# Inverse of the delta rule: 16x16 diagonal blocks solved on VectorE instead of four doubling levels, the last level on 64x64 quarters

## What was changed

The four levels for blocks of 1 to 8 go. In their place GpSimd keeps the 16x16 diagonal blocks of `LT`, VectorE packs them into `diag`, TensorE spreads row k of each block over the block's partitions with 15 selecting matmuls, and VectorE solves all 128 blocks with 15 pairs of operations on `solved`, interleaved with four units of the attention; `expand` writes the blocks back to 128x128. Two masked levels (16 and 32) follow as before, and the last level works on 64x64 quarters without a mask. Six of the 16 attention units are issued ahead of the loop, which has 12 turns. `split_mix` and `mix_lo` are made per chunk in the recurrence, in place of once in the loop.

```diff
+BLOCK = 16
+BLOCKS = P // BLOCK
+MASKED = 2 * T
+JOINS = 3 * T
+AHEAD = 6
...
+    for k in range(BLOCK - 1):
+        levels[:, (4 + k) * P:(5 + k) * P] = (part // BLOCK == free // BLOCK) & (part % BLOCK == k)
+    for n, b in enumerate((BLOCK, 2 * BLOCK)):
...
-            sp.dma_start(levels, a["levels"].rearrange("p (n c) -> p n c", n=9)).then_inc(sig("levels_loaded"), 16)
+            sp.dma_start(levels, a["levels"][:, 0:4 * P].rearrange("p (n c) -> p n c", n=4)).then_inc(sig("levels_loaded"), 16)
+            sp.wait_ge(sig("hT_lo_ready"), 2)
+            sp.dma_start(same_row, a["levels"][:, 4 * P:].rearrange("p (n c) -> p n c", n=BLOCK - 1)).then_inc(sig("same_row_loaded"), 16)
...
+            def keep_diagonal(t):
+
+                pool.wait_ge(sig("LT_ready"), t + 1)
+                if t >= 2:
+                    pool.wait_ge(sig("diag_ready"), t - 1)
+                nc.gpsimd.tensor_tensor(blocks(step_L[:, t % 2]), blocks(LT[:, t]), spread(repeat(in_block, HA), BLOCK), ALU.mult).then_inc(sig("diagonal_kept"), 1)
+
             def step(i):
 
                 n, t = i // T, i % T
-                if n == 0:
-                    pool.wait_ge(sig("chunks_ready"), t + 1)
-                if 2 <= i < T + 2:
-                    pool.wait_ge(sig("joined"), i - 1)
-                elif i >= 2:
-                    pool.wait_ge(sig("cross_done"), i - 1 - T)
+                if i < 2:
+                    pool.wait_ge(sig("diag_ready"), T)
+                else:
+                    pool.wait_ge(sig("cross_done"), i - 1)
...
+            def copy_turned(n):
+
+                act.wait_ge(sig("turned"), n + 1)
+                dst = inverse if n < T else inverseT
+                A.activation(dst[:, n % T], heads(4 + n % 2), ACT.Copy).then_inc(sig("turned_read"), 1)
...
+            for j in range(AHEAD):
+                b_of(j)
+            split_out(1)
+            copy_turned(0)
+            copy_turned(1)
+            for i in range(JOINS):
+                if i + 2 < T:
+                    copy_turned(i + 2)
+                copy_cross(i)
+                if 2 <= i < MASKED + 2:
+                    copy_turned(i - 2 + T)
+                b_of(AHEAD + i)
+                if i == 10:
+                    split_out(0)
+            b_of(AHEAD + JOINS)
+            split_mix(0)
...
-            def turn_step(t):
-
-                pe.wait_ge(sig("step_ready"), t + 1)
-                if t == 0:
-                    pe.wait_ge(sig("LT_ready"), T - 1)
-                    pe.wait_ge(sig("decay_row_ready"), T - 1)
-                if t >= 2:
-                    pe.wait_ge(sig("inverse_step"), t - 1)
+            def select_rows():
+
+                pe.wait_ge(sig("diag_ready"), T)
+                pe.wait_ge(sig("same_row_loaded"), 16)
+                pe.wait_ge(sig("LT_ready"), T)
+                pe.wait_ge(sig("decay_row_ready"), T)
+                for k in range(BLOCK - 1):
+                    M.matmul(selected_rows(k), same_row[:, k, :], diag[:, :, k + 1:BLOCK], start=True, stop=True, skip_group_check=True).then_inc(sig("selected"), 1)
...
+            def turn(n):
+
+                if n < T:
+                    pe.wait_ge(sig("inverseT_first"), n + 1)
+                else:
+                    pe.wait_ge(sig("inverse_step"), n - T + 1)
+                if n >= 2:
+                    pe.wait_ge(sig("turned_read"), n - 1)
+                src = inverseT if n < T else inverse
                 for h in range(HA):
-                    ins = M.transpose(bank[2 + t % 2][:, h * P:(h + 1) * P], step_L[:, t % 2, h, :], ident)
-                ins.then_inc(sig("joined"), 1)
-
-            def turn_inverse(i):
-
-                pe.wait_ge(sig("inverse_step"), i + 1)
-                if i >= 2:
-                    pe.wait_ge(sig("inverseT_step"), i - 1)
+                    ins = M.transpose(bank[4 + n % 2][:, h * P:(h + 1) * P], src[:, n % T, h, :], ident)
+                ins.then_inc(sig("turned"), 1)
...
+                    if i < MASKED:
+                        ins = M.matmul(bank[0][:, h * P:(h + 1) * P], step_L[:, i % 2, h, :], inverse[:, t, h, :], start=True, stop=True, skip_group_check=True)
+                    else:
+                        ins = M.matmul(bank[0][64:128, h * 64:(h + 1) * 64], LT[0:64, t, h, 64:128], inverse[0:64, t, h, 0:64], start=True, stop=True, skip_group_check=True)
                 ins.then_inc(sig("cross_done"), 1)
...
-            for i in range(T, 7 * T):
-                j = i - T
-                cross_of(i)
...
-                if i > T:
-                    join(nc, pe, m, i - 1, cross, inverseT)
-                if i - 2 < 6 * T:
-                    turn_inverse(i - 2)
...
+            select_rows()
+            for j in range(AHEAD):
+                b_of(j)
+            turn(0)
+            turn(1)
+            for i in range(JOINS):
+                if i + 2 < T:
+                    turn(i + 2)
+                cross_of(i)
+                b_of(AHEAD + i)
+                if i:
+                    join(nc, pe, m, i - 1, cross, inverseT)
+                if 2 <= i < MASKED + 2:
+                    turn(i - 2 + T)
+            join(nc, pe, m, JOINS - 1, cross, inverseT)
+            b_of(AHEAD + JOINS)
...
+            def diagonal_of(t):
+
+                dve.wait_ge(sig("diagonal_kept"), t + 1)
+                V.tensor_reduce(diag[:, HA * t:HA * (t + 1), :], step_L[:, t % 2].rearrange("p h (g c) -> p h c g", g=BLOCKS), AX, ALU.add).then_inc(sig("diag_ready"), 1)
...
+            def solve(k):
+
+                rest_of_row = solved[:, :, k + 1:BLOCK]
+                part = product[:, :, 0:BLOCK - 1 - k]
+                dve.wait_ge(sig("selected"), k + 1)
+                chain.link(V.tensor_tensor(part, solved[:, :, k:k + 1].broadcast_to([P, T * HA, BLOCK - 1 - k]), selected_rows(k), ALU.mult))
+                chain.link(V.tensor_tensor(rest_of_row, rest_of_row, part, ALU.subtract))
+
+            def expand(t):
+
+                V.tensor_tensor(blocks(inverseT[:, t]), solved[:, HA * t:HA * (t + 1), :].unsqueeze(2).broadcast_to([P, HA, BLOCKS, BLOCK]), spread(repeat(in_block, HA), BLOCK), ALU.mult).then_inc(sig("inverseT_first"), 1)
...
+            for j in range(HB):
+                logits_of(j)
+                for k in range(4 * j, min(4 * j + 4, BLOCK - 1)):
+                    solve(k)
+                probs_of(j)
+            for j in range(HB, AHEAD):
+                expand(2 * (j - HB))
+                logits_of(j)
+                expand(2 * (j - HB) + 1)
+                probs_of(j)
+            for i in range(JOINS):
+                j = AHEAD + i
                 if j < N_B:
                     logits_of(j)
-                if i > T:
+                if i:
                     step(i - 1)
                 if j < N_B:
                     probs_of(j)
                 if 3 <= j < N_B + 3 and (j - 3) % HB == HB - 1:
                     gate_b((j - 3) // HB)
-                if j in (N_B + 1, N_B + 3):
-                    n = (j - N_B) // 2
-                    dve.wait_ge(sig("w_out_hi_ready"), n + 1)
-                    V.tensor_tensor(w_out_lo[:, 2 * n:2 * n + 2, :], w_out[:, 2 + 2 * n:4 + 2 * n, :], w_out_hi[:, 2 * n:2 * n + 2, :].bitcast(F32), ALU.subtract).then_inc(sig("w_out_lo_ready"), 1)
-                if j == N_B + 5:
-                    dve.wait_ge(sig("mix_hi_ready"), 1)
-                    V.tensor_tensor(mix_lo, z_b, mix_hi.bitcast(F32), ALU.subtract).then_inc(sig("mix_lo_ready"), 1)
+                if i == 3:
+                    w_out_lo_of(1)
+                if i == JOINS - 1:
+                    w_out_lo_of(0)
+            step(JOINS - 1)
+            gate_b(T - 1)
...
             copy_u(0)
             copy_u(1)
             delta_state(0)
+            mix_lo_of(0)
```

More of the change, by code:

```diff
@@ L56 @@
 BUCKETS = 32
+BLOCK = 16
[3 more added lines that the diff above has]
+AHEAD = 6
+SELECT_AT = {0: (2, 0), 1: (2, 240), 12: (2, 464), 2: (3, 0), 3: (3, 208), 8: (3, 400), 4: (4, 0), 5: (4, 176), 6: (4, 336),
+             13: (4, 480), 7: (5, 0), 9: (5, 128), 10: (5, 224), 11: (5, 304), 14: (5, 368)}
 GROUPS2 = (3208, 0, 512, 1024, 1536, 2696, 2056)
@@ L104, in constants @@
     put("poolinv", np.concatenate([1.0 / np.minimum(t + 1, w) for w in (2, 4, 8, 16)])[None, :], 64)
[L105 to L109, removed]
+    levels = np.zeros((P, (4 + BLOCK - 1) * P), np.float32)
+    levels[:, 2 * P:3 * P] = part + free == P - 1
+    levels[:, 3 * P:4 * P] = np.where(part <= free, 0.0, NEG)
+    for k in range(BLOCK - 1):
+        levels[:, (4 + k) * P:(5 + k) * P] = (part // BLOCK == free // BLOCK) & (part % BLOCK == k)
+    for n, b in enumerate((BLOCK, 2 * BLOCK)):
         same = part // (2 * b) == free // (2 * b)
@@ L2247, in second_block @@
     inverse, inverseT = mid.take(T, HA, P), mid.take(T, HA, P)
+    same_row = Place(ring, 3 * 4096, 4 * 4096).take(BLOCK - 1, P)
     mid = Place(ring, 3 * 4096, 4 * 4096)
@@ L2262, in second_block @@
```

(175 more changed lines are left out.)

## The program it belongs to

```python
lmat = jnp.where(strict, jnp.einsum('bhnik,bhnjk->bhnij', kb, k) * decay, 0.0)
eye = jnp.eye(CHUNK, dtype=jnp.float32)
tmat = lax.linalg.triangular_solve(lmat + eye, jnp.broadcast_to(eye, lmat.shape),
                                   left_side=True, lower=True, unit_diagonal=True)
u = jnp.einsum('bhnij,bhnjd->bhnid', tmat, vb)
w = jnp.einsum('bhnij,bhnjd->bhnid', tmat, kb * jnp.exp(gc)[..., None])
```

## The kernel as it stood

| what | value |
|---|---|
| time, median of 3 executions | 1862.23 us (1860.16 to 1863.07) |
| span of the profiled execution | 1858.4 us |
| TensorE (PE) busy in the span | 1779.9 us (96%) |
| VectorE (DVE) busy in the span | 1524.3 us (82%) |
| mean granted clock of TensorE | 0.980 of full speed |
| chunk stage, 1670 to 1694 us of the span | PE busy 17.12, DVE busy 20.62 of 24.00 us |
| inverse stage, first 44 us (1694 to 1738) | PE busy 43.46, DVE busy 28.27 us |
| from 1789 us to the end | PE busy 59.95 of 69.00 us, clock 0.94 |

### Its profile

One profiled execution on the slowest core, in us unless ns is written; L12 is line 12 of the kernel. 1 busy time (PEld: TensorE's weight loads), 2 busy tenths in 40 slices (PEclk: granted clock), 3 DMA queues, 4 the chain that ended last, 5 costly groups with the idle time before them and its releaser, 6 DMA issues. The chain is left out here.

```text
span 1858.4 us, 24982 instructions
## 1 busy us (share of the span) xinstructions
PE 1779.9 (96%) x8541; PEld 1403.1 (76%) x8542; DVE 1524.3 (82%) x1704; ACT 1146.6 (62%) x1223; POOL 251.3 (14%) x199
## 2 busy tenths in 40 slices
PE   6988979999999999999999999999999799998998
PEld 3555457888888888888888888888885468878996
DVE  5466668999999999999999999999998467897652
ACT  5353326777777777777777777777764554436531
POOL 0140410000100100010010010001045000105410
PEclk9998969999999999999999999999999899999999
DMA  6022839999999999999999999999997422201001
GB/s 209 28 92 104 325 114 367 403 381 384 389 367 385 392 378 378 390 387 372 386 387 373 382 389 379 377 391 385 376 359 273 136 73 81 91 23 69 1 24 46
DMA packets 104312, 503.95 MB, mean 271 GB/s; under 512 B 18865, under 2 KB 36510, under 8 KB 53986
## 3 DMA queue, kind: packets, MB, share of 16 engines
q1 hardware_dynamic: 97202, 477.56, 67.0%
q0 software_dynamic: 7056, 25.69, 3.9%
HBM read 480.66 MB, written 22.55 MB: 271 GB/s over the span
## 5 line engine op out<-in xcount | busy, mean ns | idle before, releaser
L1761 DVE TENSOR_TENSOR part<-ring,part 128x2048 fp32r<-128x2048 f32 x258 | 585.0, 2290 | 34.8 <-ACT part L1461 34.7
L1461 ACT ACTIVATE part<-ring 128x2048 fp32r<-128x2048 f32 x256 | 486.3, 1920 | 133.9 <-PE bank L1614 75.4
L1591 PE MATMUL bank<-part,xT_hi 128*128 128x512 f32 x1536 | 392.9, 398 | 0.0
L1591 PEld LDWEIGHTS bank<-part,xT_hi 128*128 128x128 f32 x1536 | 284.1, 188 | 59.1
L1461 ACT ACTIVATE part<-rest 128x2048 fp32r<-128x2048 f32 x124 | 238.2, 1922 | 106.9 <-PE bank L1591 81.1
L1761 DVE TENSOR_TENSOR part<-rest,part 128x2048 fp32r<-128x2048 f32 x124 | 281.7, 2297 | 1.4 <-ACT part L1461 1.4
L1625 PE MATMUL bank<-part,actT_hi 128*128 128x512 f32 x1024 | 276.9, 392 | 0.8 <-DVE part L1761 0.5
L1918 POOL DMA_INDIRECT rest<-h_rows,rest x33 | 82.7, 2505 | 1031.3 <-PE bank L1574 1015.0
L1625 PEld LDWEIGHTS bank<-part,actT_hi 128*128 128x128 f32 x1024 | 189.8, 188 | 39.1 <-issue 0.9
L1591 PE MATMUL bank<-part,xT_lo 128*128 128x512 f32 x768 | 205.6, 389 | 0.0
L1591 PEld LDWEIGHTS bank<-part,xT_lo 128*128 128x128 f32 x768 | 144.2, 188 | 30.7
(11 more groups left out here) (506 smaller groups left out, 2552.2 us busy)
## 6 DMA issues: line engine op xcount, KB each, us to landing
ring<-in_w_gate_up SPq DMA_DIRECT2D x194, 1024.0 KB, 7.7
ring<-in_w_down SPq DMA_DIRECT2D x66, 1024.0 KB, 6.8
rest<-in_w_gate_up SPq DMA_DIRECT2D x62, 1024.0 KB, 8.3
rest<-in_w_down SPq DMA_DIRECT2D x62, 1024.0 KB, 7.3
expert_rows<-rest SPq DMA_DIRECT2D x31, 512.0 KB, 8.4
ring<-in_w_in SPq DMA_DIRECT2D x14, 1024.0 KB, 5.2
rest<-in_w_ada SPq DMA_DIRECT2D x8, 1536.0 KB, 6.5
ring<-in_w_out SPq DMA_DIRECT2D x16, 512.0 KB, 6.1
```

The costliest lines, as they stand in the source:

```text
L1461: nc.scalar.activation(hi[part(i, c)], raw(i, c), ACT.Copy).then_inc(sig("hi_ready"), counts)
L1591: ins = nc.tensor.matmul(bank[g][:], rows[:, c, :], w[:, g * 512:(g + 1) * 512], start=first, stop=last, skip_group_check=True)
L1761: V.tensor_tensor(lo[part(i, c)], raw(i, c), hi[part(i, c)].bitcast(F32), ALU.subtract).then_inc(sig("lo_ready"), counts)
```

## Measured

The kernel now needs 0.71% more time.

The change made the kernel slower: 1874.68 us (median of 4 executions, 1872.55 to 1876.18) against 1861.78 us before (4 executions beside it), a ratio of 1.0071 with a 95% interval of 1.0058 to 1.0083, or about 13 us. The profiled execution spans 1873.4 us against 1858.4; TensorE is busy in 1765.4 us instead of 1779.9, VectorE in 1531.8 instead of 1524.3.

A forecast was written before the change was run, and what follows sets the result against it. TensorE was taken as the limit of the inverse stage. 30 us off it, less 14 of idle time, 1.5 of packing and 3 for moved splits and gate, left some 11 us less: 1851 us, 1842 to 1861 at 8 in 10.

The forecast's parts named there:

- its idle time ahead of the first cross: Ahead of the first cross: TensorE has only six light attention units, so about 14 us of the saving become idle time.
- chunk stage, with the packing: In the chunk stage, which leans on VectorE: packing the diagonals adds about 1.5 us.
- from `uw` to the end: Behind the inverse stage: splits moved into the recurrence and the last attention gate add about 3 us.
- outside the starved stretch ahead of the loop TensorE would stay the limit: In the inverse stage: TensorE is the limit, busy in 43.46 of 44.00 us; idle time counted only before the first cross.
- the stretch ahead of the first cross: Before the first cross: about 9.5 us of solve, 5 of attention, some 6 of expanding, logits and copies; 20-odd us.
- The price of the solve's 30 linked operations: In the solve: a serial chain of 30 small VectorE operations takes about 9.5 us.
- the work taken off TensorE: In the inverse stage: fewer or smaller crosses, joins and transposes, less about 4 us of selecting matmuls, free about 30 us.
- the clock: In the starved stretch: TensorE falls to half clock, one part of the slower case ending near 1868 us; slower 0.11.
- The way to a slower kernel: Linked operations cost twice, TensorE falls to half clock when starved, moved splits delay recurrence chunks: near 1868 us; slower 0.11.
- the smaller terms: Packing adds about 1.5 us to the chunk stage; splits in the recurrence and the last attention gate about 3.

The follow-up runs named there:

- the repaired kernel: The changed kernel with ScalarE's exp and copies ahead of the transposed-inverse copy, and first logits, solve and `w_out` split moved earlier: 1857.35 us, ratio 0.9988.

## Afterwards

### Why the prediction was wrong

It said 1851 us, about 11 less; it was 13 more. Its sum took 30 us of work off TensorE, gave 14 back as idle time ahead of the loop, and added 1.5 for packing and 3 behind the inverse stage. Against this stand the windows of the two profiled executions, from the first product of the chunk stage (on VectorE) to the end; `uw` is the first use of the inverses:

| term | forecast, us | measured, us |
|---|---|---|
| TensorE's busy time, from the chunk stage's last product for `AT` to `uw` | -30 | -14.8 (82.0 to 67.2) |
| its idle time ahead of the first cross | +14 | +16.0 (3.2 to 19.2) |
| its idle time in the loop behind it | 0 | +11.9 (0.7 to 12.6) |
| chunk stage, with the packing | +1.5 | +0.7 (16.3 to 17.0) |
| from `uw` to the end | +3 | -0.5 (81.7 to 81.2) |
| sum | -11.5 | +13.3 |

**Wrong, and the main cause of the loss: that outside the starved stretch ahead of the loop TensorE would stay the limit.** The sum let idle time arise only there. In fact the loop of 12 turns took 63.4 us with TensorE busy in 50.9: it waited 12.5 us for VectorE's results in the attention units. The change had moved ScalarE's exp behind the copy of a transposed inverse, whose transposes TensorE issues at the very end of the turn. An idle ScalarE then held a ready exp, and the probabilities came late for the next turn. With those two statements swapped, and nothing else, the loop took 53.4 us, TensorE's waits fell to 4.9, and the ratio of the kernel's time to that of the kernel before fell from 1.0071 to 1.0020, about 9.5 us. With VectorE's order changed instead, the waits stayed and the kernel was slower (1.0111). A loop in which TensorE had been busy 79.6 of 80.3 us had hidden such an order; with TensorE busy a third less, the order of the other engines set the pace. The prediction added up work and did not follow the order of ScalarE's statements in the diff.

**Wrong in size: the stretch ahead of the first cross.** It was counted as 9.5 us of solve, 5 of attention and 6 of expanding, logits and copies, 20-odd us in all. From the last product for `AT` to the first cross it took 35.5 us, where 5.6 stood before. TensorE's idle time in it stayed near the forecast all the same, since it was busy in 16.3 us of it, where the sum left some 6. The price of the solve's 30 linked operations was about right (10.2 us). Two waits were missing. The selecting matmuls were counted as TensorE's work only, but the first logits are queued behind all of them and the solve behind the logits, so VectorE stood idle for 6.4 us. And the split of `w_out`, 1.9 us on ScalarE, stands ahead of the first copies. With the logits and the split moved forward the stretch took 29.1 us and the kernel's ratio fell to 1.0048, about 4.3 us. With this and ScalarE's order together it stood at 0.9988 (0.9978 to 0.9998), so the two together account for the whole loss. Leaving out the solve's operations alone, in the changed kernel, shortened the start by 7.9 us and the time by about 6.3, the loop being 1.4 longer.

**Wrong in size, and what kept the repaired kernel from the forecast gain: the work taken off TensorE.** Counted in groups the 30 us were right: crosses, joins and transposes cost 67.4 us before (25.8, 21.1, 4.2, 14.4 and 1.9) and 31.6 in the changed kernel (9.3, 2.7, 8.5, 2.6 and 8.5), and the selecting matmuls put 5.6 back, so 30 us went. But the time that TensorE was busy fell by 14.8 only. The attention's groups, with the same products, rose by 6.7 us (`b_logits` 11.5 to 13.9, `b_weigh` 11.5 to 13.5, `b_turn` 7.0 to 9.0, `b_values` 4.2 to 4.5), six of their units now standing in a stretch with a granted clock of 0.65. The rest is overlap: TensorE's groups add up to 101.6 us in 82.0 us of busy time before, and to 78.1 in 67.2 after, so a group taken out of the full loop freed less than its own time. With both orders put right, TensorE's idle time was 14 us above that of the kernel before, which is what the sum had allowed, but its busy time only 15.8 us below. How much of this is the clock and how much the lost overlap was not separated.

**Half right: the clock.** The way to a slower kernel named a fall to half clock in the starved stretch; it came (0.65 on average there). Its cost is an estimate from rows: the last group of transposes ahead of the first cross took 1.08 us where one takes 0.60 at full clock, and the first cross 1.91 instead of 1.06, about 1.3 us. The first two groups of transposes ran at half clock as well, but the copies behind them waited for the split of `w_out` anyway. The selecting matmuls also ran below full clock at first, and what they would have taken at full clock stays open.

**About right in sum, not in place: the smaller terms.** For packing the diagonals 1.5 us were forecast; the chunk stage grew by 0.7, and the last two packings, 1.9 us, fell into the start. Three us were set aside for the splits moved into the recurrence and the last attention gate. From the start of `uw` to the end the kernel took 81.2 us against 81.7: the splits cost nothing there. The gate did cost, but ahead of it: TensorE waited 2.1 us for it before `uw`, and one half of the `w_out` split stood in VectorE's queue ahead of the gate:

```profile
1788.95 2.28 DVE L3369 TENSOR_TENSOR w_out_lo<-ring,w_out_hi 128x2048 fp32r<-128x2048 f32 x1
...
1791.48 0.68 DVE L3364 TENSOR_TENSOR rest<-bank,rest 128x512 f32<-128x512 f32 x1
...
1792.21 0.49 PE L3031 MATMUL bank<-ring 128*128 128x128 f32 x2 [2.08 <-DVE rest L3364]
```

What stays open is how short the start can be made. That part of it is serial by nature is argued from the timeline; the shortest that a run showed with the solve in it is 29.1 us.

### What to carry to other kernels

When a change takes work off the engine that bounds a loop, the saving is only as large as the distance to the next limit, and that limit can be the order of statements on an engine that is mostly idle: for every engine, ask of each statement what the one ahead of it waits for. A copy that waits for the last product of a turn should stand behind everything that is ready earlier. And what leaves is less than the engine's groups say: products that overlapped their neighbours, or that now run in a starved stretch at a lower clock, give back less (here 14.8 us of 30). A new serial stretch in front of a full loop costs its length less the work that it takes out of the loop, and its first instruction's place in each queue counts as much as its operations.

### What the runs showed of the hardware

Two operations of the solve took three times their length. In the timeline of the changed kernel, the subtraction (L3322, both inputs in SBUF):

```profile
1709.10 0.33 DVE L3321 TENSOR_TENSOR rest<-rest,bank 128x176 f32<-128x176 f32 x1
1709.46 1.16 DVE L3322 TENSOR_TENSOR rest<-rest 128x176 f32<-128x176 f32 x1
...
1711.01 0.33 DVE L3322 TENSOR_TENSOR rest<-rest 128x160 f32<-128x160 f32 x1
```

and GpSimd's masking at that time:

```profile
1709.16 1.26 POOL L2444 TENSOR_TENSOR ring<-ring,rest 128x512 f32<-128x512 f32 x1
```

The subtraction of 176 columns ended at 1710.6, just after GpSimd's operation at 1710.4; its multiplication with one input in PSUM took 0.33 us while GpSimd's operation was beginning, and the next subtraction of 160 columns 0.33 alone. The same happened at 1714.71 (0.92 us for 96 columns), and to three scalings of 384 columns in the loop (1.00, 0.99 and 1.00 us instead of 0.42). "SBUF — State Buffer" of the Trainium skill, section "Who interferes with whom", says that a VectorE instruction with two inputs in SBUF contends with a GpSimd instruction that reads SBUF; the two subtractions agree. The cost here is about 1.5 us in the solve. Which of the two started first mattered: the scaling of `qgT` in the chunk stage (128x512, both inputs in SBUF) took 0.68 us in three of four chunks before, where it started ahead of GpSimd's masking or ran without it, 1.38 in the fourth, and 1.17 to 1.24 us in all four of the changed kernel, where the masking started first.
